# The order table of a hybrid attention and state-space layer: more predecessors, and one weight load moved

## What was changed

In STREAM, the block of weights "xs0" comes before the last piece of the first quarter of x, (0, 3). In plan(), several pieces get other predecessors: the transposes of xs0 and xs1 (on SyncE's queue, or the copies of those done on TensorE) come after the state matmul "st" of the last chunk of the step two before; xdd comes after the "st" two chunks earlier; the token-major gates (tokD) come after "att" of two steps earlier instead of "oaf"; and oam comes also after "att" of the step before. In two lines an expression is written more simply. No engine program changes but by the order of its pieces.

```diff
--- before.py
+++ after.py
@@ -278,7 +278,7 @@
 TILE = 20.8
 GROUPS0 = [(0, 4), (4, 8), (8, 12), (12, 14)] + [(j, j + 1) for j in range(14, 24)]
 GROUPS = [(4 * j, 4 * j + 4) for j in range(6)]
-STREAM = [(0, 1), "k", (0, 2), (0, 3), "xs0", "q", "xs1", (1, 0), (1, 1), (1, 2), (1, 3), "B", "C",
+STREAM = [(0, 1), "k", (0, 2), "xs0", (0, 3), "q", "xs1", (1, 0), (1, 1), (1, 2), (1, 3), "B", "C",
           "tok0", "tok1", "tok2", "tok3", (2, 0), (2, 1), (2, 2), (2, 3)]
 
 
@@ -449,7 +449,7 @@
         if kind == "tr":
             r = rank_of[u[1:]]
             add("pe", r + 10, 0.25, u, [("fin", u[1], s)] + freed)
-            prior = [("st", 4 * s - 5)] if u[1] == "B" else [("y", 4 * s - 5), ("xd", 4 * s - 5)]
+            prior = [("st", 4 * s - 5 - (s % 4 == 1))] if u[1] == "B" else [("y", 4 * s - 5), ("xd", 4 * s - 5), ("st", 4 * s - 5 - (s % 4 == 1))]
             add("act", r + 10, act(512), ("trc", u[1], s), [u] + (prior if s >= 2 else []))
             continue
         r = rank_of[u]
@@ -501,13 +501,13 @@
             add("act", r + 10, act(512), ("tanh", kind, s), [("tap", kind, s, 0)])
             before = [("tanh", kind, s)]
             if s >= 2 and kind in ("B", "C"):
-                before += [("y", 4 * s - 5)] + ([("tr" if not on_pe(s - 2) else "tr", "B", s - 2)] if kind == "B" else [])
+                before += [("y", 4 * s - 5)] + ([("tr", "B", s - 2)] if kind == "B" else [])
             if kind in ("xs0", "xs1") and FORD[u] >= 2:
                 before += [("tr",) + w for w in FORD if FORD[w] == FORD[u] - 2]
             add("dve", r + 10, dve(512), ("fin", kind, s), before)
             if kind != "C" and not on_pe(s):
-                prior = [("st", 4 * s - 5 - (s % 4 == 1 and s > 1 and (4 * s - 5) % 16 == 15))] if kind == "B" else [
-                    ("y", 4 * s - 5), ("xd", 4 * s - 5)]
+                prior = [("st", 4 * s - 5 - (s % 4 == 1))] if kind == "B" else [
+                    ("y", 4 * s - 5), ("xd", 4 * s - 5), ("st", 4 * s - 5 - (s % 4 == 1))]
                 add("sp", r + 14, 0.5, ("tr", kind, s), [("fin", kind, s)] + prior, (131072, 160.0, 6.0))
         else:
             tt = int(kind[3:])
@@ -515,7 +515,7 @@
             before = [back] if back in g.pieces else []
             add("act", r - 40, act(128) + act(384), ("tokA", kind, s), [made] + before + att_end(s - 2))
             add("dve", r - 40, dve(128) + dve(256), ("tokD", kind, s), [("tokA", kind, s)] + (
-                [("oaf", s - 2, 1), ("uu", 4 * s - 5)] if s >= 2 else []))
+                [("att", s - 2, 1), ("uu", 4 * s - 5)] if s >= 2 else []))
 
     for s in range(32):
         i, q = s // 4, s % 4
@@ -551,7 +551,7 @@
                 before.append(("pv", s, kb - 1))
             add("pe", rk, mm(129) * (4 - max(j, 0)), ("pv", s, kb), before)
             if j == -1:
-                add("dve", rk, 2 * dve(258), ("oam", s), [("pv", s, kb), ("oaf", s - 1, 1)])
+                add("dve", rk, 2 * dve(258), ("oam", s), [("pv", s, kb), ("oaf", s - 1, 1), ("att", s - 1, 1)])
             if j in (1, 3):
                 add("dve", rk, dve(258) + 0.3, ("oaf", s, j // 2), [("pv", s, kb)] + (
                     [("att", s - 1, j // 2)] if s else []))
@@ -572,7 +572,7 @@
             add("act", t - 2, 4 * act(128, 1), ("dec", n), [("sel", n)] + tables(q) + ([("y", n - 2)] if n >= 2 else []))
             if c < 15:
                 add("pool", t - 3, pool(256), ("xdd", n), tok_ready(("xs0", "xs1"), s) + tables(q) + (
-                    [("y", n - 2)] if n >= 2 else []))
+                    [("y", n - 2), ("st", n - 2 - (n % 16 == 1))] if n >= 2 else []))
             add("pool", t - 1, pool(256), ("xd", n), tok_ready(("xs0", "xs1"), s) + ([("sq", n - 1)] if n else []))
             add("pe", t - 3, mm(128), ("cb", n), [("fin", "B", s), ("fin", "C", s)] + (
                 [("cbc", n - 1)] + [("car", n - 1)] * ((n - 1) % 16 < 15) if n else []))
```

## What the kernel has to compute

```python
proj = x @ w_in                                  # (b, 2048, 10280)
q, k, v, f_logit, z_att, z_ssd, xbc, dt_raw = jnp.split(proj, ...)
log_f = jax.nn.log_sigmoid(f_logit + b_forget)
att = fox_attention(q, k, v, log_f)              # 8 heads of 128: softmax(q.k/sqrt(d) + F[t] - F[s]), causal
att = att * jax.nn.silu(z_att)
xbc = jax.nn.silu(causal_depthwise_conv(xbc, conv_w, conv_b))     # 4 taps
xs, Bm, Cm = jnp.split(xbc, ...)
dt = jax.nn.softplus(dt_raw + dt_bias)
y = ssd_chunked(xs, dt, -jnp.exp(a_log), Bm, Cm) # 32 heads of 64, 8 groups, chunks of 128: decayed state carried on
y = gated_group_rmsnorm(y + d_skip * xs, z_ssd, ssd_norm_w)
out = layer_norm(alpha * x + jnp.concatenate([att, y], -1) @ w_out)
```

## The kernel as it stood

| | |
|---|---|
| median of three executions | 1704.09 us |
| profiled execution, its own time | 1706.03 us |
| span of its slowest core (core 1) | 1704.2 us |
| spans of all cores | 1689.2 to 1704.2 us |
| VectorE, GpSimd and ScalarE busy | 1150.0, 900.2 and 826.6 us |
| bytes moved on the core | 191.48 MB, 112 GB/s |

### One profiled run, no edit

One profiled execution on the slowest core, in us unless ns is written; L12 is line 12 of the kernel. 1 busy time (PEld: TensorE's weight loads), 2 busy tenths in 40 slices (PEclk: granted clock), 3 DMA queues, 4 the chain that ended last, 5 costly groups with the idle time before them and its releaser, 6 DMA issues.

```text
span 1704.2 us, 34473 instructions; the slowest of 8 cores (1689.2 to 1704.2 us)
## 1 busy us (share of the span) xinstructions
PE 1646.6 (97%) x9108; PEld 803.3 (47%) x9108; DVE 1150.0 (67%) x2342; ACT 826.6 (49%) x1979; POOL 900.2 (53%) x1377
## 2 busy tenths in 40 slices
PE   5999999999999999999999998999999999999997
PEld 2444445454455445454555454445545544444443
DVE  2567768675876887578768875788777756444444
ACT  2756656555666666466666665656555610000000
POOL 2154646655665667456755774567666623222221
PEclk9999999999999999999999999999999999999999
DMA  9945774696458156624762375237565677544421
GB/s 177 149 58 93 105 119 86 108 125 98 101 101 141 48 103 123 106 62 95 123 108 65 84 124 65 63 84 131 105 120 103 186 224 184 151 138 136 136 93 74
DMA packets 193705, 191.48 MB, mean 112 GB/s; under 512 B 118828, under 2 KB 137132, under 8 KB 189292
## 3 DMA queue, kind: packets, MB, share of 16 engines
q1 hardware_dynamic: 164348, 126.89, 31.9%
q0 software_dynamic: 29168, 62.40, 24.6%
HBM read 198.74 MB, written 39.85 MB: 140 GB/s over the span
## 4 chain that ended last, share of the span: by engine, by line
PE 87%; DMA 7%; DVE 2%; issue 2%; POOL 1%; ACT 1%; SPq 0%; DVEq 0%; POOLq 0%; ACTq 0%
PE bank L935 35%; PE bank L922 23%; PE bank L1044 19%; DMA rowb<-arowd 3%; PE bank L999 3%; PE bank L975 3%; DMA xtok<-xsf 2%; DMA xq<-xT 1%; PE bank L1022 1%; PE bank L1034 1%; PE bank L1026 1%; DMA mixd<-yn 1%; DVE acc L1297 0%; PE bank L1011 0%; POOL t L1589 0%
## 5 line engine op out<-in xcount | busy, mean ns | idle before, releaser
L935 PE MATMUL bank<-xq,slab 128*128 128x512 bf16 x3072 | 729.6, 381 | 3.0 <-ACT acc L1122 2.8
L922 PE MATMUL bank<-slab,xq 128*128 128x512 bf16 x2048 | 486.4, 382 | 4.4 <-ACT acc L1122 2.6
L935 PEld LDWEIGHTS bank<-xq,slab 128*128 128x128 bf16 x3072 | 294.2, 98 | 310.8 <-issue 12.0
L1297 DVE SCALAR_TENSOR_TENSOR acc<-u,cst,acc 128x512 f32<-128x512 f32 x384 | 329.5, 863 | 56.2 <-ACT acc L1122 26.8
L922 PEld LDWEIGHTS bank<-slab,xq 128*128 128x128 bf16 x2048 | 197.8, 98 | 214.6 <-issue 10.1
L1178 ACT ACTIVATE dec<-rowb,nb 128x128 bf16<-128x128 f32 x512 | 162.9, 391 | 35.4 <-PE bank L1026 31.9
L1044 PE MATMUL bank<-wo,mTa 128*128 128x512 bf16 x704 | 163.6, 379 | 0.0
L1164 ACT ACTIVATE P<-bank,boff 128x512 bf16<-128x512 f32 x192 | 131.2, 683 | 59.5 <-PE bank L975 59.0
L1446 DVE SCALAR_TENSOR_TENSOR xt<-xt,bank 128x512 f32<-128x512 f32 x64 | 43.8, 685 | 142.9 <-PE bank L1044 142.9
L1562 POOL TENSOR_TENSOR xdd<-xtok,dtde 128x256 bf16<-128x256 bf16 x120 | 85.1, 710 | 101.6 <-PE bank L1034 69.1
L1196 ACT ACT_TABLE_LOAD x1 | 1.3, 1283 | 276.3 <-DVE xt L1466 276.3
(11 more groups left out here) (123 smaller groups left out, 2260.2 us busy)
## 6 DMA issues: line engine op xcount, KB each, us to landing
slab<-whalf POOLq DMA_DIRECT2D x70, 512.0 KB, 7.0
rowb<-arowd SPq DMA_DIRECT2D x128, 256.0 KB, 3.9
xt<-x_tok SPq DMA_DIRECT2D x16, 1024.0 KB, 5.1
out<-xt SPq DMA_DIRECT2D x15, 1024.0 KB, 3.9
gbc<-growd SPq DMA_DIRECT2D x32, 256.0 KB, 4.3
mixd<-yn SPq DMA_DIRECT2D x128, 64.0 KB, 3.0
xq<-xT POOLq DMA_DIRECT2D x15, 512.0 KB, 31.8
wo<-w_out POOLq DMA_DIRECT2D x11, 512.0 KB, 9.6
```

What stands on the lines that cost most here:

```text
L922: ins = e.matmul(bk[:, :], xq[q][:, 4 * j + k, tt * 128:(tt + 1) * 128], sv[:, k, :], start=j == 0 and k == 0, stop=j == 3 and k == 3)
L935: ins = e.matmul(bk[0:w, :], sv[:, 4 * j + k, :], xq[q][:, 4 * j + k, :], start=j == 0 and k == 0, stop=j == 3 and k == 3)
L1297: e.scalar_tensor_tensor(out=a[:, :], in0=U[v % 3][:, k:k + 512], scalar=cw2[:, blk * 4 + k:blk * 4 + k + 1], in1=a[:, :], op0=ALU.mult, o ...
```

## Measured

The edit saved 0.83% of the run time.

The changed kernel takes 1691.32 us (median of four executions, 1690.48 to 1694.07). Its ratio to the kernel before is 0.9917, with a 95% interval of 0.9889 to 0.9945: faster by 0.8%. In the two profiled executions the median span of the eight cores fell from 1696.0 to 1685.8 us. Some executions of these kernels run with one die at a lower granted clock and some per cent longer; they are left out of all medians and ratios here.

A forecast was written before the change was run, and what follows sets the result against it. The prediction took TensorE to bound the kernel, busy for 1646.6 of 1704.2 us. It summed 1704.1 + 1.5 (opening) - 3.5 (predecessors) = 1702.1 us and predicted 1702 us, with a range of 1692 to 1713.

The forecast's parts named there:

- The bound: Whole kernel: TensorE busy for 1646.6 of 1704.2 us, so a better order could win only from 57.6 us of idle time.
- The opening: Start of the kernel: fetching xs0 ahead of the last piece of x ends no wait and loses 1.5 us.
- the shift of the gate matmuls: Opening, TensorE: the last four gate matmuls (25.99 us) move behind sixteen matmuls of k and xs0, 3.5 us later.
- The predecessors: All five engines: named waits alter the order a little and shorten TensorE's stalls on transposed x and carry, 3.5 us won.
- the case named likeliest: Whole kernel: time within 0.5% of the kernel before, chance 0.58.
- the terms of the sum: Whole kernel: 1704.1 us before, plus 1.5 lost in the opening, minus 3.5 won by the predecessors, gives 1702.1 us.
- The fear that a new order would put an instruction ahead of one needed sooner: Eight head groups, once each at some 2 us, plus the opening's loss: about 1720 us; slower by over 0.5%, chance 0.20.

## Afterwards

### Why the prediction was right and where it was wrong

The main cause, which the prediction did not see: one added line in the scheduler, that xdd comes after the state matmul st of two chunks earlier. (Of a chunk, xdd is the input of its state matmul, scaled on GpSimd; st is the state matmul and y the output matmul, both on TensorE.) GpSimd's program always did that wait. The scheduler didn't know of it, took xdd for ready once y of that chunk was done, and put it ahead of three other pieces of GpSimd: t1x and uu, which finish y for ScalarE, and the halo, which VectorE's convolution needs. In three places it had also put st 3.3 to 7.8 us behind y on TensorE (4.99, 7.79 and 3.26 us on core 3, chunks 44, 60 and 92). There GpSimd stood still with ready work behind xdd (11.54 us before chunk 62), ScalarE stood behind GpSimd (7.04 us) and TensorE behind ScalarE (4.17 us). With that line alone the kernel's ratio to before is 0.9907 (0.9871 to 0.9944), against 0.9917 (0.9889 to 0.9945) for the whole change; with the old order and only those three xdd moved behind the ready work it is 0.9924 (0.9903 to 0.9945).

- The bound, that TensorE is the limit and all that an order can win is its idle time: nearly right, and too low, since a wait also slows the work after it. The stall of 4.17 us cost 5.8 to 7.3 us, core by core. On core 3, which lost 7.0, the granted clock was 0.55 in the six microseconds after it, and 1.00 in the changed kernel; a matmul of 128x512 started every 0.43 us instead of every 0.22. The Trainium skill's page "TensorE: Matmul & The Clock Gate", section "HAM oscillation — how this bites in real kernels", states that a long enough wait makes the matmuls after it start at the halved clock; the trace agrees here (0.55 after the wait of 4.17 us).
- The opening, that loading xs0 ahead of the last piece of x ends no wait and loses about 1.5 us: right in sum, not in detail. With the load order alone the ratio is 1.0015 (0.9991 to 1.0038), and the median core (of each execution, the median of the eight cores' spans) is 1.2 us slower, give or take 2. TensorE loses 3.5 to 4.1 us up to 80 us, close to the 3.5 us that the shift of the gate matmuls was worked out at, and has most or all of them back by 115 us. A wait did end: the kernel before waited on the carry near 100 us, 4.00 us on core 1, behind a row load issued at 81.75 us that landed at 98.08; after the change the like load landed at about 97.9 us, and TensorE, which came later, no longer waited. That this landing sets the point in both was read from the two traces and not tried by itself.
- The predecessors, that they alter the order a little on all engines and win 3.5 us: this is the step that failed. It treated them as one shuffle and took a third of two waits of one core, on the transposed x (6.2 us) and the carry (5.1 us). The first came and went between cores, and core 3 had none. Of the second, 4.00 us stood in the opening, which the line on xdd leaves as it was (with that line alone it was still there, up to 4.3 us); the other 1.11 us, at 557 us, did stand on all eight cores and is one of the waits that the line on xdd ended. The largest wait after the first matmul that all eight cores shared, 4.2 us for P (the attention weights that ScalarE makes), stood in the same view and was passed over. What the runs showed in its place: the line on xdd alone took 10.5 us off the median core, three times the 3.5 us, and all other predecessors of the change alter no engine's order at all.
- The forecast of 1702.1 us, no change, was therefore 10.8 us high. The measured 1691.32 us lies 0.7 us under the low end of the range, 1692, and the case named likeliest, within 0.5%, did not come. That the range came so near is owed to its width and not to the terms of the sum. The fear that a new order would put an instruction ahead of one needed sooner was the right mechanism with the wrong sign: the order before did that, and the change took it away.

How it could have been read beforehand: the longest wait after the first matmul that is common to all cores, followed back engine by engine through instructions that stand idle with ready work behind them, ends at xdd and st, which are the two names in one of the diff's lines. The Trainium skill's page "Perfetto Trace Analysis", section "Optimization Strategy", says to take the gaps of the bounding engine and find which instruction updates the semaphore it waits for; here that had to be done three times, and on ScalarE and on GpSimd the instruction that would have released the next engine was itself ready but stood behind another one that waited.

### What to carry to other kernels

When a list is ordered by a model, compare the model's predecessors with the waits that the engines really do; here the missing one cost nothing in most places, and a stall in three where the model had put the real predecessor 3.3 to 7.8 us late. An instruction that waits early in its engine's order costs what stands behind it, so it is the ready work behind the waiting instruction that one looks for, on idle engines too. Lateness by itself does not cost: in the changed kernel the state matmuls of those three chunks come 1.1 to 2.0 us behind y, but others come as late as any did, and TensorE does not wait for it. Timeline of GpSimd and TensorE on core 3, cut (L1022 is y, L1034 st, L1589 uu, L1562 xdd):

```profile
622.28 0.28 PE L1022 MATMUL bank<-xtok,dec 128*128 128x64 bf16 x4
...
625.24 0.87 POOL L1589 TENSOR_TENSOR t<-t,gz 128x256 f32<-128x256 f32 x1 [0.20 <-POOL t L1584]
...
631.22 0.27 PE L1034 MATMUL bank<-xdd,btok 128*128 128x256 bf16 x1
631.65 0.61 POOL L1562 TENSOR_TENSOR xdd<-xtok,dtde 128x256 bf16<-128x256 bf16 x1 [0.75 <-PE bank L1034]
```

Here st comes 8.94 us behind y, later than at any place in the kernel before; GpSimd idles 0.75 us on it because its other work went first, and TensorE is busy for all of the 15 us from 619 to 634.

### What the runs showed of the hardware

After a wait of TensorE of 4.17 us its granted clock was 0.55 over the next six microseconds on core 3, for 1.00 in the like stretch of the changed kernel, and the wait cost 7.0 us there. All eight cores had this wait; over twelve microseconds from its start four of them were granted 0.86 of the clock and lost 5.8 to 6.0 us, the other four 0.72 and lost 6.7 to 7.3. A wait of 1.72 us in the same place, in the run with three xdd moved, left the clock at 1.00 and cost 1.9 us.

The landing of the transposes of x through the DMA queue varied more than expected, 2.4 to 22.1 us with a median of 4.0 us in one trace of the kernel before; TensorE's waits for them, up to 5.3 us, come and go between cores and executions and must not be put down to a change on the word of one trace.
